# Weight transfers in twelve spaced pieces, constants between the first chunks, and earlier first evictions in an eight-core layer kernel

## The chip, the cores and the metric

The kernel runs on the 8 cores of one Trainium2 chip, as one program on all of them. Each core has TensorE (PE), VectorE (DVE), ScalarE (ACT), GpSimd (POOL) and SyncE (SP), and 16 DMA engines that bring data from HBM. The metric is the device time of the slowest core, in microseconds. The cores don't talk to each other: each computes the last 32 tokens of a causal window of its own (core c gets the first 32(c+1) tokens, right-aligned in 256 places), and all do the same amount of work.

## The reference

The program computes two layers, one behind the other, for 256 tokens of width 1024 in float32:

```python
def hybrid_layer(x, ...):
    proj = rmsnorm(x, norm_mix_g) @ w_in          # q, k, v, u_pool, gate logits: 4096 columns
    attn = moba_attention(rope(norm(q)), rope(norm(k)), v)   # 8 heads of 64
    pooled = multiscale_pool_mixer(u_pool, w_pool, pool_scale)
    x = x + (g0 * (attn @ w_branch_attn) + g1 * (pooled @ w_branch_pool)) @ w_out
    up = causal_depthwise_conv(rmsnorm(x, norm_ffn_g) @ w_up, conv_w, conv_b)
    return x + (silu(gate) * val) @ w_down

def second_block(x, c, ...):
    mod = silu(c) @ ada_w + ada_b                  # six shifts, scales, gates
    u = modulate(rmsnorm_2(x, norm_mix_g), sh_mix, sc_mix)
    p = u @ w_in
    y_conv = conformer_conv(p[..., :1024], ...)    # 31 causal taps, layer norm, silu
    y_rwkv = rwkv7_mix(p[..., 1024:], ...)         # 8 heads, state of 64 x 64
    x = x + gt_mix * (concatenate([y_conv, y_rwkv]) @ w_out)
    x = x + gt_ffn * peer_ffn(modulate(rmsnorm_2(x, norm_ffn_g), ...), w_q, sub_keys, u, v)
    return rmsnorm_2(x, final_g)
```

`peer_ffn` makes queries (`w_q`, 1024 x 2048), scores 128 x 128 product keys, and gathers the 16 best experts of each of 8 heads and token.

## The kernel before

**Chunks.** Nearly all weights come as chunks of 128 x 1024 numbers (512 KB) into a ring of four slots, `raw`. For each chunk ScalarE writes a rounded copy `w_hi` (L619) and VectorE the rest, `w_lo = raw - w_hi` (L1012); this pair of steps is called `split`. TensorE multiplies three times for each 128 x 128 tile (L1696 to L1698: high by high, high by low, low by high), so a chunk is 24 matmuls. ScalarE then evicts the tile from one of two banks (L702). SyncE (SP) issues the loads in order; the load of chunk b waits until chunk b - 4 has been split (`lo_ready`). The split of chunk j + 3 (`AHEAD`) stands in ScalarE's program ahead of the eviction of tile j, and TensorE's chunk j waits for the eviction of tile j - 2 (`tile_taken`).

**The first chunks.** SP loads chunk 0, the four parts of x, then chunks 1, 2 and so on. ScalarE's own queue loads the table of vectors `vec` (475 columns) at the start and, behind the splits of chunks 1 and 2, the kept constants (640 columns: identity, ones, iota), all other constants (3552 columns) and the pool weights. Then it squares x (L623, eight steps) for the norm. VectorE sums the squares (L1018), TensorE sums them over the partitions behind chunk 2 (L1851), and VectorE makes the factors at tile 3.

**The recurrent mixer.** After the last chunk (`chunk_used` at `CHUNKS`) the memory of `raw`, `w_hi`, `w_lo` and `x_pair` is used again as `spare`, for the output weights (eight rows of 1024 columns) and half of the query weights (four rows of 2048 columns). The other half goes to a place that is free only after the product stage. This stage (`NEUMANN`, ten steps for four pairs b) inverts the 64 x 64 triangular systems with 64 products; each is 8 matmuls of 64 x 64 (L2168, L2170), evicted by VectorE or ScalarE, and each raises `neu_prod` by one. Ahead of it stand the Gram matrices (L2110), masked by VectorE (L1381). GpSimd adds the identity to them (L1649) and then makes the 31 taps of the depthwise convolution on its own (L1658, L1667, last step L1670). TensorE sums the convolution over channels at step 7, pair 0 (`W1_AFTER`, L2144), for the layer norm. `PROD[s, b, k]` is the number of products up to that one.

Behind it come the output product (L2252), the queries (L2292), the routing, and 32 rounds of gathered experts.

Of the kernel before, what the change touches and what calls it, by code (L numbers as in the profile page):

```python
# [5 lines left out]
F32 = mybir.dt.float32  # L6
F32R = mybir.dt.float32r
U32 = mybir.dt.uint32
ACT = mybir.ActivationFunctionType
ALU = mybir.AluOpType  # L10
# [177 lines left out]
PROD, EVICTED = count_products()  # L188
FACTORS_AT, RK_AT, BONUS_READ_AT = 1, 2, 3
# [23 lines left out]
def build(nc, ins, out):  # L213

    with ExitStack() as ctx:
# [282 lines left out]
        def spare_four(n):  # L498
            return spare[:, 4 * n:4 * n + 4]

        def out_rows(k):
            return spare[:, k]
# [20 lines left out]
        def _(sp):  # L523
# [20 lines left out]

            load(W_IN, ins["w_in"], 0)
            for p in range(4):
                sp.dma_start(x_flat[:, 512 * p:512 * p + 512], xT[:, 512 * p:512 * p + 512]).then_inc(x_landed[p], 16)
            for b in range(W_OUT):
                if b:
                    load(W_IN + b, *((ins["w_in"], input_chunk(b)) if b < BRANCH else (ins["w_branch"], b - BRANCH)))  # L550
                if b in (12, 14, 16):
                    ada_load((b - 12) // 2)
                if 22 <= b < 22 + ADA_EARLY - ADA_RING:
                    ada_load(b - 22 + ADA_RING)
# [36 lines left out]
            for n in range(2):  # L591
                sp.dma_start(spare_four(n), ins["w_out2"][4 * n:4 * n + 4].rearrange("k p c -> p k c")).then_inc(S("out_landed"), 16)
            for n in range(2):
                sp.dma_start(spare_four(2 + n).rearrange("p (k a) c -> p k (a c)", a=2), ins["w_q"][2 * n:2 * n + 2].rearrange("k p c -> p k c"))\
                  .then_inc(S("query_landed0"), 16)
# [12 lines left out]
        def _(act):  # L608
# [12 lines left out]
            def square(k, dst):  # L621

                act.activation(dst[:, k], xres[:, k], ACT.Square).then_inc(S("norm_sq"), 1)  # L623
# [14 lines left out]
            act.dma_start(vec[:, :], packed).then_inc(S("vec_landed"), 16)  # L638
            act.wait_ge(S("pads_zero"), 1)
            act.activation(warm[:, :], mixb[:, 0, 0:1], ACT.Sqrt)  # L640
            split(0)
# [7 lines left out]
            act.dma_start(kept[:, :], consts[:, 0:KEPT]).then_inc(S("kept_landed"), 16)  # L649
            act.dma_start(arena[:, 0:NCONST - KEPT], consts[:, KEPT:NCONST]).then_inc(S("consts_landed"), 16)  # L650
            act.dma_start(wpool[:, :, :].rearrange("p a b -> p (a b)"), wpool_d).then_inc(S("table_landed"), 16)

            for k in range(KT):
                square(k, mixed)

# [41 lines left out]
            for j in range(32):  # L697
                split(j + AHEAD)
# [11 lines left out]
                if j == 2:  # L710
                    token_stds()
                if j == 10:
                    act.wait_ge(S("kept_landed"), 16)
                    modulation_input()
# [286 lines left out]
        def _(dve):  # L1001
# [44 lines left out]
            split(0)  # L1046
# [6 lines left out]
            split(1)  # L1053
            split(2)
# [82 lines left out]
            for j in range(32):  # L1137
# [3 lines left out]
                split(j + AHEAD)  # L1141
                if j == 3:
                    token_factors()
                if j in GATES_SCALED:
                    gates_scaled(GATES_SCALED.index(j))
                if j == 5:
                    dve.wait_ge(S("kept_landed"), 16)
                    for e in range(2):
                        own.mark(dve.tensor_tensor(pick[:, e:e + 1], ident[:, 32 * e:32 * e + 1], ident[:, 64 + 32 * e:65 + 32 * e], ALU.add))
                    own.wait()  # L1150
                    dve.sem_inc(S("picks"), 1)
                if j == 8:
                    dve.wait_ge(S("consts_landed"), 16)
# [441 lines left out]
        def _(pool):  # L1595
# [3 lines left out]
            pool.wait_ge(S("consts_landed"), 16)  # L1599
# [93 lines left out]
        def _(pe):  # L1693
# [104 lines left out]
            reduce_fresh(0, "norm_lo", 0, 1)  # L1798
# [44 lines left out]
            for j in range(32):  # L1843
# [4 lines left out]
                if j == 2:  # L1848
                    pe.wait_ge(S("kept_landed"), 16)
# [6 lines left out]
                if 5 <= j < 9:  # L1856
                    pair = j - 5
                    pe.wait_ge(S("consts_landed"), 16)
# [406 lines left out]
            pe.wait_ge(S("out_landed"), 32)  # L2265
# [48 lines left out]
            pe.wait_ge(S("query_landed0"), 32)  # L2314
# [134 lines left out]
```

## Time and profile before

| | us |
|---|---|
| median of three runs | 690.65 |
| lowest and highest of the three | 689.02, 691.12 |
| the profiled execution | 692.71 |
| its span on the slowest core (core 0) | 690.9 |
| spans of the eight cores | 681.7 to 690.9 |

| busy on core 0 | us | share of the span |
|---|---|---|
| TensorE matmuls | 568.3 | 82% |
| VectorE | 430.8 | 62% |
| ScalarE | 310.8 | 45% |
| GpSimd | 99.6 | 14% |

The page gives busy time of each engine, slices of the span, the DMA queues, the chain of work that ended last, and the costliest groups of instructions. Times in the trace are microseconds from the start of the span, durations of one instruction nanoseconds. "Issue" in the chain is time in which the engine waited for nothing that the profile shows. The trace can be asked for the stretches of the program; the rows that matter here stand below.

### The profile page before, as it was taken

Reading aid. Unit: us, or ns where it says so; the run is one execution under the profiler, and the core shown is the slowest. Engines: PE = TensorE matmul, PEld = TensorE weight load, DVE = VectorE, ACT = ScalarE, POOL = GpSimd, SP = SyncE. Lnnn points to the kernel's source line nnn. Section 1 sums busy time; section 2 is a strip of 40 time slices with the busy share of each in tenths; the row PEclk is TensorE's granted clock in tenths of the full one; section 3 lists DMA queues with packets and bytes.
Section 4 is the critical chain, followed back from the end, with each engine's and each line's share of the span. In section 5 each row is a group of like instructions: output and inputs, shape, how many; then the busy total and the mean of one; then the engine's idle time right before and its main releaser. Section 6 shows DMA issues by size and latency. Waiting matters only on the chain.

```text
span 690.9 us, 14144 instructions; the slowest of 8 cores (681.7 to 690.9 us)
## 1 busy us (share of the span) xinstructions
PE 568.3 (82%) x5810; PEld 503.2 (73%) x5810; DVE 430.8 (62%) x800; ACT 310.8 (45%) x613; POOL 99.6 (14%) x143
## 2 busy tenths in 40 slices
PE   6799999999989999999999999978669784233333
PEld 6799889999968999999999977977669742000000
DVE  4444787986737788867888668553525226855444
ACT  5544554476436666656656555663323412200001
POOL 0026900000000000000000001000780003134320
PEclk9999999999989999999999999998989968555555
DMA  8884387776692777776789743672940513999994
GB/s 250 269 244 130 116 247 241 213 245 184 186 311 97 224 240 253 240 241 210 266 257 304 232 143 101 201 223 68 309 179 4 185 62 112 313 342 343 342 342 160
DMA packets 35072, 149.06 MB, mean 216 GB/s; under 512 B 3776, under 2 KB 4160, under 8 KB 29632
## 3 DMA queue, kind: packets, MB, share of 16 engines
q1 hardware_dynamic: 29392, 110.24, 50.8%
q0 software_dynamic: 4608, 33.56, 14.3%
q10 hardware_dynamic: 1008, 4.36, 2.3%
q8 instruction: 46, 0.75, 0.4%
q14 instruction: 18, 0.15, 0.1%
HBM read 148.01 MB, written 0.13 MB: 214 GB/s over the span
## 4 chain that ended last, share of the span: by engine, by line
PE 63%; DMA 16%; DVE 9%; issue 6%; ACT 4%; SPq 0%; POOL 0%; DVEq 0%; POOLq 0%; ACTq 0%
PE bank L1696 15%; PE bank L1698 14%; PE bank L1697 14%; DMA arena<-in_uv,arena 10%; PE bank L2170 4%; DMA raw<-in_w_in 4%; DMA raw<-in_w_up 2%; ACT w_hi L619 2%; DVE w_lo L1012 1%; PE bank L1995 1%; PE bank L2335 1%; PE bank L2292 1%; PE bank L1746 1%; PE bank L2252 1%; PE bank L1736 1%
## 5 line engine op out<-in xcount | busy, mean ns | idle before, releaser
L1696 PE MATMUL bank<-x_pair,w_hi 128*128 128x256 f32 x800 | 233.1, 291 | 13.4 <-ACT arena L702 4.3
L1697 PE MATMUL bank<-x_pair,w_hi 128*128 128x256 f32 x800 | 227.5, 284 | 0.0
L1698 PE MATMUL bank<-x_pair,w_lo 128*128 128x256 f32 x800 | 227.5, 284 | 0.0
L1012 DVE TENSOR_TENSOR w_lo<-raw,w_hi 128x1024 fp32r<-128x1024 f32 x123 | 152.4, 1240 | 59.8 <-ACT w_hi L619 59.3
L1696 PEld LDWEIGHTS bank<-x_pair,w_hi 128*128 128x128 f32 x800 | 154.7, 193 | 22.7 <-issue 12.5
L1697 PEld LDWEIGHTS bank<-x_pair,w_hi 128*128 128x128 f32 x800 | 154.7, 193 | 0.1
L1698 PEld LDWEIGHTS bank<-x_pair,w_lo 128*128 128x128 f32 x800 | 154.5, 193 | 0.0
L619 ACT ACTIVATE w_hi<-raw 128x1024 fp32r<-128x1024 f32 x123 | 129.5, 1053 | 29.1 <-DMA raw<-in_w_in 16.7
L2335 PE MATMUL bank<-arena 128*32 128x256 f32 x256 | 34.4, 634 | 73.6 <-DVE arena L1564 73.6
L2335 PEld LDWEIGHTS bank<-arena 128*32 128x32 f32 x256 | 6.6, 141 | 100.8 <-DVE arena L1564 100.5
L1556 DVE SCALAR_TENSOR_TENSOR arena<-arena 128x1024 f32<-128x1024 f32 x32 | 39.3, 1228 | 42.8 <-DMA arena<-in_uv,arena 42.8
L1696 PE MATMUL bank<-f_hi,w_hi 128*128 128x256 f32 x184 | 52.4, 285 | 1.0 <-DVE f_lo L1242 1.0
L1697 PE MATMUL bank<-f_lo,w_hi 128*128 128x256 f32 x184 | 52.1, 283 | 0.0
L1698 PE MATMUL bank<-f_hi,w_lo 128*128 128x256 f32 x184 | 52.1, 283 | 0.0
L1643 POOL COPY arena<-arena 128x64 f32<-128x64 f32 x8 | 2.7, 336 | 334.1 <-DVE arena L1034 334.1
L988 ACT ACTIVATE arena<-arena 128x1 f32<-128x1 f32 x32 | 6.5, 203 | 91.4 <-DVE arena L1556 91.4
L1688 POOL DMA_INDIRECT arena<-in_uv,arena x32 | 33.7, 1053 | 70.0 <-PE bank L2335 55.6
L1230 DVE SCALAR_TENSOR_TENSOR arena<-arena,vec 128x256 f32<-128x256 f32 x44 | 21.3, 484 | 33.0 <-ACT arena L791 32.7
L2170 PE MATMUL bank<-arena 64*64 64x64 f32 x896 | 33.9, 233 | 8.6 <-issue 8.6
L2170 PEld LDWEIGHTS bank<-arena 64*64 64x64 f32 x896 | 32.1, 147 | 9.4 <-issue 9.1
L1696 PEld LDWEIGHTS bank<-f_hi,w_hi 128*128 128x128 f32 x184 | 35.3, 192 | 1.3 <-DVE f_lo L1242 1.2
L1123 DVE SCALAR_TENSOR_TENSOR arena<-arena,csil 128x1024 f32<-128x1024 f32 x28 | 35.8, 1280 | 0.1
(345 smaller groups left out, 828.2 us busy)
## 6 DMA issues: line engine op xcount, KB each, us to landing
raw<-in_w_in SPq DMA_DIRECT2D x54, 512.0 KB, 5.6
arena<-in_ada SPq DMA_DIRECT2D x48, 512.0 KB, 7.1
raw<-in_w_up SPq DMA_DIRECT2D x44, 512.0 KB, 7.0
raw<-in_w_down SPq DMA_DIRECT2D x22, 512.0 KB, 5.9
raw<-in_w_branch SPq DMA_DIRECT2D x8, 512.0 KB, 7.5
raw<-in_w_out SPq DMA_DIRECT2D x8, 512.0 KB, 4.6
spare<-in_w_out SPq DMA_DIRECT2D x2, 2048.0 KB, 14.3
spare<-in_w_q SPq DMA_DIRECT2D x2, 2048.0 KB, 25.9
```

Source lines behind the costliest of these rows:

```text
L619: act.activation(w_hi[:, s], raw[:, s], ACT.Copy).then_inc(hi_ready, 1)
L1012: dve.tensor_tensor(w_lo[:, s], raw[:, s], w_hi[:, s].bitcast(F32), ALU.subtract).then_inc(lo_ready, 1)
L1123: m = dve.scalar_tensor_tensor(acc, place, csil[:, k:k + 1], acc, ALU.mult, ALU.add)
L1230: own.mark(dve.scalar_tensor_tensor(cv[:, h], upad[:, h, 1:257], tap[1], cv[:, h], ALU.mult, ALU.add))
L1556: dve.scalar_tensor_tensor(dots_out[:, i % 2], uv[:, i % UV_RING, 0:D], 1.0, u_rows, ALU.mult, ALU.mult, accum_out=dots[:, i:i + 1])\
L1688: pool.indirect_dma_start(uv[:, i % UV_RING], None, ins["uv"], bass.IndirectOffsetOnAxis(expert[:, i:i + 1], 0))\
L1696: pe.matmul(o, w, xh, start=start, stop=False, skip_group_check=True)
L1697: pe.matmul(o, w, xl, start=False, stop=False, skip_group_check=True)
L1698: return pe.matmul(o, wl, xh, start=False, stop=stop_, skip_group_check=True)
L1736: m = pe.matmul(ada_bank(g)[r, :], c_wide[:, k], place[:, e * 512:e * 512 + 512], start=k < 2, stop=k >= KT - 2)
L2170: m = pe.matmul(o, MAT[lhs][rc, b, u], C("eye64")[rc] if rhs == "turn" else MAT[rhs][rc, b, u], start=True, stop=True)
L2335: m = pe.matmul(z_bank[OWN * q:OWN * q + OWN], placed[:, i % 2], uv[:, i % UV_RING, D + q * QCOLS:D + q * QCOLS + QCOLS], start=i == 0, st ...
```

## The change

At the start, the eight first columns of `vec` (the gain of the norm) are loaded alone on ScalarE's queue. The rest, the constants and the pool weights go into SP's queue, in seven pieces between chunks 1 and 7. The waits of their readers change to fit. Chunk 0 is split in two halves of 512 columns, and TensorE starts on the first. ScalarE evicts tiles 0 and 1 ahead of the splits of chunks 3 and 4, and the squares go behind these evictions in two fours. VectorE splits chunks 3 and 4 ahead of its sum of squares. The norm's matmuls go from tile 2 to 4, ScalarE's square roots from 2 to 4, VectorE's factors from 3 to 5.

After the last chunk, the output weights go out as eight transfers of 512 KB instead of two of 2048, and the first query weights as four of 1024 KB instead of two of 2048. The first two are issued at once; each other one waits until the product stage has come to a certain count.

```diff
+def products_before(piece):
+    return 1 + max(PROD.values()) * piece // 16
...
             for b in range(W_OUT):
+                if b == 2:
+                    sp.dma_start(vec[:, KT:], packed[:, KT:]).then_inc(S("kept_landed"), 16)
+                if b == 4:
+                    sp.dma_start(kept[:, :], consts[:, 0:KEPT]).then_inc(S("kept_landed"), 16)
+                if b == 4:
+                    const_load(("head", "same_token"), S("head_landed"))
+                if b == 5:
+                    const_load(("rot", "sin"), S("consts_landed"))
+                if b == 6:
+                    const_load(("inv_count",), S("consts_landed"))
+                if b == 7:
+                    const_load(("causal",), S("consts_landed"))
+                    sp.dma_start(wpool[:, :, :].rearrange("p a b -> p (a b)"), wpool_d).then_inc(S("table_landed"), 16)
...
             sp.wait_ge(chunk_used, CHUNKS)
-            for n in range(2):
-                sp.dma_start(spare_four(n), ins["w_out2"][4 * n:4 * n + 4].rearrange("k p c -> p k c")).then_inc(S("out_landed"), 16)
-            for n in range(2):
-                sp.dma_start(spare_four(2 + n).rearrange("p (k a) c -> p k (a c)", a=2), ins["w_q"][2 * n:2 * n + 2].rearrange("k p c -> p k c"))\
-                  .then_inc(S("query_landed0"), 16)
+            for k in range(KT):
+                if k >= 2:
+                    sp.wait_ge(S("neu_prod"), products_before(k - 2))
+                sp.dma_start(out_rows(k), ins["w_out2"][k]).then_inc(S("out_landed"), 16)
+            for k in range(4):
+                sp.wait_ge(S("neu_prod"), products_before(KT - 2 + 2 * k))
+                sp.dma_start(query_rows_at(k).rearrange("p a c -> p (a c)"), ins["w_q"][k]).then_inc(S("query_landed0"), 16)
...
-            act.dma_start(vec[:, :], packed).then_inc(S("vec_landed"), 16)
+            act.dma_start(vec[:, 0:KT], packed[:, 0:KT]).then_inc(S("vec_landed"), 16)
...
-            split(0)
+            act.wait_ge(landed[0], 16)
+            own.mark(act.activation(w_hi[:, 0, 0:512], raw[:, 0, 0:512], ACT.Copy))
+            act.activation(w_hi[:, 0, 512:1024], raw[:, 0, 512:1024], ACT.Copy).then_inc(hi_ready, 1)
...
             for j in range(32):
-                split(j + AHEAD)
+                if j >= 2:
+                    split(j + AHEAD)
                 act.wait_ge(chunk_used, j + 1)
...
                 m.then_inc(S("tile_taken"), 1)
-                if j == 2:
+                if j == 0:
+                    split(AHEAD)
+                if j < 2:
+                    for k in range(4 * j, 4 * j + 4):
+                        square(k, mixed)
+                if j == 1:
+                    split(1 + AHEAD)
+                if j == 4:
+                    act.wait_ge(S("kept_landed"), 32)
                     token_stds()
...
-            split(1)
-            split(2)
+            for b in range(1, 5):
+                split(b)
             sum_squares(0, mixed)
...
-                split(j + AHEAD)
-                if j == 3:
+                if j >= 2:
+                    split(j + AHEAD)
+                if j == 5:
                     token_factors()
...
-            pool.wait_ge(S("consts_landed"), 16)
+            pool.wait_ge(S("head_landed"), 16)
+            pool.wait_ge(S("consts_landed"), 48)
...
-            reduce_fresh(0, "norm_lo", 0, 1)
+            pe.wait_ge(S("dve_step"), 2)
+            for k in range(KT):
+                if k == 4:
+                    pe.wait_ge(lo_ready, 1)
+                pe.wait_ge(S("norm_lo"), k + 1)
...
-                if j == 2:
-                    pe.wait_ge(S("kept_landed"), 16)
+                if j == 4:
+                    pe.wait_ge(S("kept_landed"), 32)
                     pe.wait_ge(S("norm_sum"), 1)
...
-            pe.wait_ge(S("out_landed"), 32)
+            pe.wait_ge(S("out_landed"), 16 * KT)
...
-            pe.wait_ge(S("query_landed0"), 32)
+            pe.wait_ge(S("query_landed0"), 64)
```

With 64 products, the counts waited for are 1, 5, 9, 13, 17 and 21 for output rows 2 to 7, and 25, 33, 41 and 49 for the four query transfers.

SP's queue at the start, before (a row is one instruction, `x9` nine alike; `in_consts` are the constants, `in_vec` the vectors, `in_xT` is x):

```order
L532 DMA raw<-in_w_in 128x1024
L547 DMA xres<-in_xT 128x512 x4
L532 DMA raw<-in_w_in 128x1024 x3
L532 DMA raw<-in_w_in 128x1024 [waits lo_ready] x9
L543 DMA arena<-in_ada 128x1024
```

and now:

```order
L558 DMA xres<-in_xT 128x512 x4
L537 DMA raw<-in_w_in 128x1024
L561 DMA vec<-in_vec 128x467
L537 DMA raw<-in_w_in 128x1024 x2
L563 DMA kept<-in_consts 128x640
L554 DMA arena<-in_consts 128x1504
L537 DMA raw<-in_w_in 128x1024 [waits lo_ready]
L554 DMA arena<-in_consts 128x640
L537 DMA raw<-in_w_in 128x1024 [waits lo_ready]
L554 DMA arena<-in_consts 128x1024
L537 DMA raw<-in_w_in 128x1024 [waits lo_ready]
L554 DMA arena<-in_consts 128x384
```

The vectors now stand behind chunk 1, and the constants and pool weights in pieces ahead of chunks 4 to 7, where before only chunks stood.

ScalarE from the split of chunk 2 to the eviction of tile 2 (`w_hi<-raw` a split, `arena<-bank` an eviction, `arena<-xres` a square), before:

```order
L619 ACTIVATE w_hi<-raw 128x1024 [waits landed2]
L649 DMA kept<-in_consts 128x640
L650 DMA arena<-in_consts 128x3552
L651 DMA arena<-in_w_pool 128x512
L623 ACTIVATE arena<-xres 128x256 x8
L619 ACTIVATE w_hi<-raw 128x1024 [waits landed3]
L702 ACTIVATE arena<-bank 128x256 [waits chunk_used]
L619 ACTIVATE w_hi<-raw 128x1024 [waits chunk_used,landed0]
L702 ACTIVATE arena<-bank 128x256 [waits chunk_used]
L717 ACTIVATE arena<-arena 128x512 [waits tile_taken]
L619 ACTIVATE w_hi<-raw 128x1024 [waits chunk_used,landed1]
L702 ACTIVATE arena<-bank 128x256 [waits chunk_used]
```

and now:

```order
L645 ACTIVATE w_hi<-raw 128x1024 [waits landed2]
L724 ACTIVATE arena<-bank 128x256 [waits chunk_used]
L645 ACTIVATE w_hi<-raw 128x1024 [waits landed3]
L649 ACTIVATE arena<-xres 128x256 x4
L724 ACTIVATE arena<-bank 128x256 [waits chunk_used]
L649 ACTIVATE arena<-xres 128x256 x4
L645 ACTIVATE w_hi<-raw 128x1024 [waits chunk_used,landed0]
L747 ACTIVATE arena<-arena 128x512 [waits tile_taken]
L645 ACTIVATE w_hi<-raw 128x1024 [waits chunk_used,landed1]
L724 ACTIVATE arena<-bank 128x256 [waits chunk_used]
```

The first two evictions moved ahead of the squares and the splits of chunks 3 and 4; the third still stands behind the split of chunk 5 (`landed1`).

SP's queue after the last chunk, before:

```order
L592 DMA spare<-in_w_out 128x4x1024 [waits chunk_used]
L592 DMA spare<-in_w_out 128x4x1024
L594 DMA spare<-in_w_q 128x2x2048 x2
L599 DMA arena<-in_w_q 128x2048 [waits neu_prod]
L599 DMA arena<-in_w_q 128x2048 x2
```

and now (output rows 0 and 1 stand ahead of these):

```order
L618 DMA spare<-in_w_out 128x1024 [waits neu_prod] x6
L621 DMA spare<-in_w_q 128x2048 [waits neu_prod] x4
L625 DMA arena<-in_w_q 128x2048 [waits neu_prod]
L625 DMA arena<-in_w_q 128x2048 x2
```

Ten of the twelve transfers now wait for a count of products; the last three rows' loads still wait for all 64.

## Rows read from the trace of the kernel before

**Rows 1.** Spans and clocks of all cores.
```profile
core 0: 690.9 us, clock 0.891
...
core 3: 688.9 us, clock 0.889
...
core 7: 689.9 us, clock 0.888
```

**Rows 2.** Timeline of ScalarE, 0 to 90 us: start, duration, line, in brackets idle before.
```profile
16.31 2.57 ACT L623 ACTIVATE arena<-xres 128x256 f32<-128x256 f32 x8 [0.62 <-issue]
...
19.73 0.36 ACT L702 ACTIVATE arena<-bank 128x256 f32<-128x256 f32 x1
...
28.44 1.06 ACT L619 ACTIVATE w_hi<-raw 128x1024 fp32r<-128x1024 f32 x1 [6.46 <-DMA raw<-in_w_in]
```

**Rows 3.** Timeline of TensorE's matmuls, 0 to 66 us.
```profile
20.14 0.39 PE L1696 MATMUL bank<-x_pair,w_hi 128*128 128x256 f32 x1 [1.49 <-ACT arena L702]
...
29.82 0.39 PE L1696 MATMUL bank<-x_pair,w_hi 128*128 128x256 f32 x1 [2.80 <-ACT arena L702]
...
36.49 0.36 PE L1696 MATMUL bank<-x_pair,w_hi 128*128 128x256 f32 x1
```

**Rows 4.** SyncE's timeline at 22.7 us, and DMA issues there: KB, us to landing.
```profile
22.72 0.33 SPq L532 DMA_DIRECT2D raw<-in_w_in  x1
...
raw<-in_w_in SPq DMA_DIRECT2D x1, 512.0 KB, 9.5
```

**Rows 5.** Windows: length, busy PE, PEld, DVE, ACT, POOL, PEclk, DMA share, GB/s.
```profile
24.00:28.00 4.00, 3.03 (x25) 2.82 (x24) 0.00 (x0) 0.00 (x0) 0.00 (x0) 1.00 0.90 302
28.00:32.00 4.00, 2.18 (x18) 2.18 (x19) 1.23 (x1) 2.98 (x6) 0.45 (x1) 1.00 0.78 267
```

**Rows 6.** Chain of work that ended last, 470 to 575 us: start, us, what.
```profile
485.97 3.64 issue
...
494.57 2.62 issue
...
501.07 3.28 issue
...
507.94 2.67 issue
...
512.37 6.89 PE bank L2170 x170
...
520.48 4.68 PE bank L2170 x160
```

**Rows 7.** DMA issues of 478 to 483 us; the instruction queue in 488 to 520 us.
```profile
spare<-in_w_q SPq DMA_DIRECT2D x2, 2048.0 KB, 25.9
...
q8 instruction: 5, 0.08, 1.0%
```

**Rows 8.** Windows of the product stage, columns as in rows 5.
```profile
502.00:508.00 6.00, 3.59 (x126) 3.51 (x126) 1.40 (x4) 1.54 (x4) 5.45 (x14) 1.00 0.99 360
508.00:514.00 6.00, 3.39 (x67) 3.39 (x68) 1.15 (x3) 0.38 (x1) 5.53 (x14) 0.64 0.23 90
...
520.00:526.00 6.00, 5.92 (x196) 5.79 (x194) 3.65 (x9) 2.65 (x7) 0.00 (x0) 1.00 0.03 5
```

**Rows 9.** Last convolution step, then L2144, cores 0, 3, 7 in turn: ns, starts.
```profile
L1670 POOL TENSOR_TENSOR arena<-arena,vec x1: 403/403/403, 517.3 to 517.3; 128x128 f32<-128x128 f32 x1
...
L2144 PE MATMUL bank<-arena,kept x8: 276/276/297, 526.3 to 527.1; 128*128 128x32 f32 x8
...
L1670 POOL TENSOR_TENSOR arena<-arena,vec x1: 400/400/400, 520.7 to 520.7; 128x128 f32<-128x128 f32 x1
...
L2144 PE MATMUL bank<-arena,kept x8: 276/276/297, 523.6 to 524.4; 128*128 128x32 f32 x8
...
L1670 POOL TENSOR_TENSOR arena<-arena,vec x1: 401/401/401, 521.7 to 521.7; 128x128 f32<-128x128 f32 x1
...
L2144 PE MATMUL bank<-arena,kept x8: 276/276/297, 528.2 to 529.0; 128*128 128x32 f32 x8
```

More of the change, by code:

```diff
@@ L543, in ada_load, with const_load @@
                 sp.dma_start(place, ins["ada"][n]).then_inc(slot_landed[s], 16)
+            def const_load(names, landed_):
+                a = CAT[names[0]]
+                end = CAT[names[-1]] + dict(CONSTS)[names[-1]]
+                sp.dma_start(arena[:, a - KEPT:end - KEPT], consts[:, a:end]).then_inc(landed_, 16)
             load(W_IN, ins["w_in"], 0)
@@ L648, in _ @@
             split(2)
[L649 to L654, printed above, removed]
             def token_stds():
@@ L709, in _ @@
                 m.then_inc(S("tile_taken"), 1)
-                if j == 2:
+                if j == 0:
[7 more added lines that the diff above has]
+                    act.wait_ge(S("kept_landed"), 32)
                     token_stds()
                 if j == 10:
-                    act.wait_ge(S("kept_landed"), 16)
+                    act.wait_ge(S("kept_landed"), 32)
                     modulation_input()
@@ L1045, in _ @@
             rstd_, y_ = rstd, mixed
-            split(0)
+            dve.wait_ge(S("act_step"), 1)
+            own.mark(dve.tensor_tensor(w_lo[:, 0, 0:512], raw[:, 0, 0:512], w_hi[:, 0, 0:512].bitcast(F32), ALU.subtract))
+            dve.wait_ge(hi_ready, 1)
+            dve.tensor_tensor(w_lo[:, 0, 512:1024], raw[:, 0, 512:1024], w_hi[:, 0, 512:1024].bitcast(F32), ALU.subtract).then_inc(lo_ready, 1)
             dve.wait_ge(S("vec_landed"), 16)
@@ L1146, in _ @@
                 if j == 5:
-                    dve.wait_ge(S("kept_landed"), 16)
+                    dve.wait_ge(S("kept_landed"), 32)
                     for e in range(2):
@@ L1152, in _ @@
                 if j == 8:
-                    dve.wait_ge(S("consts_landed"), 16)
+                    dve.wait_ge(S("consts_landed"), 48)
                 if j == 9:
@@ L1796, in _ @@
                 pe.matmul(bank[6][:, 0:TOK], mixb[:, 0, 0:P], mixb[:, 0], start=True, stop=True)
-            reduce_fresh(0, "norm_lo", 0, 1)
+            pe.wait_ge(S("dve_step"), 2)
[3 more added lines that the diff above has]
+                pe.wait_ge(S("norm_lo"), k + 1)
+                c = slice(k * P, k * P + P)
+                m = three(bank[0][:, 0:TOK], w_hi[:, 0, c], w_lo[:, 0, c], x_hi[:, k], x_lo[:, k], k == 0, k == KT - 1)
+            m.then_inc(chunk_used, 1)
             def score(h):
@@ L1857, in _ @@
                     pair = j - 5
-                    pe.wait_ge(S("consts_landed"), 16)
+                    pe.wait_ge(S("head_landed"), 16)
                     pe.wait_ge(S("qk_sq"), pair + 1)
```

## The prediction, made before the change was run

> **What bounds the kernel now.** I read the span of each core first, since the time is that of the slowest one [rows 1]: core 0 sets the end at 690.9 us, core 7 is 1.0 us behind it and core 3 2.0 us. So a gain that one core has and another lacks is worth only what the slowest core keeps. The profiled run took 692.71 us, which is 1.8 us around its span and 2.06 us above the median of 690.65; I work out differences inside the trace and take them off the median.
>
> Then I followed the chain of work in the two stretches that the diff touches. In the first, TensorE waits for evictions and these for weights. ScalarE takes tile 0 only at 19.73, because eight squares (16.31, 2.57 us) and the split of chunk 3 stand ahead of it [rows 2]; TensorE sat 1.49 us for it. It evicts tile 2 after the split of chunk 5, whose weights landed at 28.44, after 6.46 us of waiting [rows 2]. TensorE starts chunk 4 at 29.82 after 2.80 us idle [rows 3], and from there runs without a gap: chunk 6 starts at 36.49 [rows 3]. Chunk 5 was late because 1776 KB of constants on ScalarE's queue (128 x 3552 columns) ran beside it, and the DMA engines were busy 0.90 and 0.78 of this time [rows 5].
>
> In the second stretch, from 484 us on, the chain has four gaps called issue: 3.64, 2.62, 3.28 and 2.67 us, 12.2 us together [rows 6]. In them TensorE waits for no semaphore. They fall while the four 2 MB transfers are in flight: the two of query weights needed 25.9 us to land (median) [rows 7]. At 502 to 508 us the DMA engines are 0.99 busy; at 520 to 526, at 0.03, TensorE is busy 5.92 of 6.00 us with 196 records and no gap [rows 8]. In 488 to 520 us the instruction queue moved only 0.08 MB in 5 packets, 16 KB each, at 1.0% of 16 engines times 32 us, so 1.0 us each [rows 7]. Between two gaps TensorE runs some 126 matmul records (126 in 502 to 508 [rows 8]), each with its weight load, about as many instructions each time, as if one packet fed them. I read the gaps as the fetch of TensorE's next 16 KB of instructions, standing behind weight packets.
>
> A gap also costs clock. The granted clock was 0.64 in 508 to 514 (part of it at 1.2, the rest at 2.4 GHz) and 1.00 in 520 to 526 [rows 8]; a record of L2170 took 6.89/170 = 40.5 ns from 512.37 on, where the clock was low, and 4.68/160 = 29.3 ns from 520.48 on [rows 6].
>
> **First part: constants in pieces, evictions early.** Sizes (128 partitions x columns x 4 B) from the order rows. Ahead of chunk 7's weights stand, in both versions, the same 7709.5 KB: vectors 237.5, x 1024, eight chunks 4096, constants 2096, pool weights 256. Chunk 7's load was issued at 22.72 and needed 9.5 us [rows 4], so it landed at 32.2. Nothing is taken away, so I leave that at 32.2. What changes is the order. Chunk 5 is now complete after 5725.5 KB, 1984 KB earlier. That is 2.03 MB at 302 and 267 GB/s [rows 5], some 7.2 us: it lands at 25.0, not 28.4. Chunk 6 (960 KB earlier than chunk 7) lands at 28.8. Split, eviction and start took 29.82 - 28.44 = 1.4 us [rows 2, 3].
> Chunk 4: 25.0 + 1.4 = 26.4 (before 29.82). A chunk is 2.9 us (24 matmuls, 0.12 us apart) and the norm's matmuls, now behind chunk 4, 0.9. Chunk 5: 30.2, where chunk 6's landing also allows it (28.8 + 1.4). Then 2.9 and 0.8 for the head sums: chunk 6 at 33.9; chunk 7's landing allows 33.6. Before: 36.49. Gain 2.6 us; I take **2.4**.
> Ahead of that TensorE gains 1.5 us at tile 0 (the squares are moved behind the evictions) and some at the half-chunk start, but all of it ends at the wait for chunk 5's landing; it is counted at nothing. Bounds: if chunk 7 lands at 35.1 instead of 32.2, the gain is 0, and beyond that a loss; if chunk 5 lands at 24.1 and nothing holds TensorE behind it, it is 3.4. SP's wait for a free ring slot now holds the constants queued behind it too, but the DMA engines have a backlog of several transfers then, which hides it. VectorE's token factors move from tile 3 to 5, 2.1 us of work, and are first needed at tile 8, some 10 us later: nothing. GpSimd waits for three constant pieces instead of one, at about 30.7 instead of 28.3; its next work needs tile 8 at 47: nothing.
>
> **Second part: twelve spaced transfers.** Two of 512 KB go out at once, six more after products 1, 5, 9, 13, 17, 21 of 64, and four of 1024 KB after 25, 33, 41, 49. A product is 8 matmuls with two records each, 16 x 29.3 ns = 0.47 us, so four products last 1.9 us and a 512 KB transfer at 330 GB/s 1.6 us: DMA is still 0.85 busy, but at most one transfer stands ahead of a fetch. Before, the gaps ended 7 us apart (489.61, 497.19, 504.35, 510.61) [rows 6]; 128 records last 3.75 us. With 1.0 us for the packet and 1.6 or 3.2 us of queue, a fetch takes between some 2.6 and 5 us; a remaining gap is 0 to 1.3 us, at most 5 us together over four blocks, perhaps 2. The weights are needed at 552 and 564, 20 us after the last of these transfers: nobody waits for them.
> So TensorE alone would be 12.2 - 2 + 2.8 (10 us at the low clock, 1 - 29.3/40.5 = 0.28 of them lost) = 13 us earlier at step 7 of the 64-product stage. It can't be: there L2144 sums the convolution, which GpSimd makes meanwhile in 31 taps, ending at 517.3 + 0.4 = 517.7 on core 0; L2144 starts at 526.3 [rows 9]. GpSimd's start hangs on VectorE's masks, ahead of the first gap, so it stays. Gain on core 0: 8.6 us at most. On core 3 the convolution ends at 521.1 and L2144 starts at 523.6: **2.5** at most; on core 7 it is 528.2 - 522.1 = 6.1 [rows 9].
> What is late next is thus GpSimd, and TensorE's idle time moves from four gaps into one wait of 4 to 6 us. After a gap the clock was low for some 3 to 7 us, 0.28 of it lost: 1 to 1.9 us. I charge **1.5**.
>
> A rule against this change: the Trainium skill (DMA: Bandwidth & Descriptors, Bandwidth) says that transfers should be at least 1 MiB to reach 75% of peak. The 512 KB loads of this kernel's rings and their neighbours move 267 to 302 GB/s [rows 5], and nobody waits for these pieces, so even a quarter off their rate would change no term.
>
> **The sum.** Core 0: -2.4 - 8.6 + 1.5 = -9.5. Core 3: -2.4 - 2.5 + 1.5 = -3.4, from 688.9 to 685.5, and core 7, -2.4 - 6.1 + 1.5, from 689.9 to 682.9. Core 3 is now the slowest, 5.4 us under 690.9. That gives 690.65 - 5.4 = 685.2; which core has the bad luck differs from run to run, so I say **685.0**.
>
> **Rivals.**
> (1) The gaps stay, since spaced transfers at 0.85 duty still stand ahead of most fetches, or since the gaps are not fetches. For it: the duty. Against it: gap-free work as soon as DMA is idle. Then TensorE reaches L2144 at most 1 to 2 us earlier and the first part's 2.4 is left: 690.65 - 3.4 = 687.2.
> The Trainium skill (Runtime: NRT & Kernel Launch, Instruction fetch mechanics) gives 16 KiB blocks of 256 instructions and calls the cost of crossing one "mostly hidden"; the packets and the spacing here agree with the block, and the 12.2 us speak against hidden. If they were hidden, this rival would hold.
> (2) The early lead is lost, because one queue serves constants and chunks more slowly. Chunk 7 would have to land after 35.1. Only the second part stays, on core 3 -2.5 + 1.5 = -1.0, from 688.9 to 687.9, 3.0 under 690.9: 687.7.
> (3) Slower: the clock. TensorE idles 4 to 6 us in one piece at L2144; if the low clock then holds from 518 until the output products at 553 - 5 = 548, 26 to 30 us, it loses 0.28 of them, 8 us, more than core 3's 4.9: 690.65 - 4.9 + 8 = 693.8. It decides from 17 us of low clock; the lows seen here last up to 7.
> (4) Both parts fail, or gain what one run differs from another: 690.
>
> **Chances.** Forecast (682.5 to 687) 0.62; rival 1: 0.15; rival 2: 0.08; rival 3: 0.05; rival 4: 0.10. A measurement of this kernel tells 0.3% (2.07 us) from no change. Faster by more: 0.62 + 0.15 + 0.08 less a little where they end near 688.6, 0.83. Within: 0.11. Slower: 0.06. The range reaches down to the case that all cores gain like core 0 less the clock (690.65 - 9.5 = 681.2) and a bit more for a fast stream, 680.5, and up past rivals 1 and 2 to 689.0.
>
> **What would show it.** Chunk 4 starting at 26 to 27 and chunk 6 at about 34 on core 0; chunk 5's weights at 25. Issue gaps between 484 and 516 of under 4 us in sum. TensorE's idle time ahead of the convolution's sum put down to GpSimd, 3 to 6 us, with a low clock behind it. A conv sum 33 to 34 us after the first product group on every core. I am wrong if the gaps stay near 7 us apart, if chunk 6 starts after 36, or if the low clock runs on to 548.

## The result, and the profile after

The changed kernel took 685.14 us (median of 6 runs, 682.74 to 685.87) beside 690.93 for the kernel before in the same comparison, a ratio of 0.9899 (95% interval 0.9874 to 0.9925). In a later comparison it was 685.1 beside 692.88, ratio 0.9885 (0.9859 to 0.9911). So it gains 1.0 to 1.2%, and 685.0 was forecast. The profiled run took 684.95, its span is 683.1. Some executions of any version fall in a slower state of the chip, with a lower clock on one or both halves of the cores; every time, ratio and trace here is of executions outside it.

Spans after, which answer to [rows 1]:

```profile
core 0: 677.9 us, clock 0.899
...
core 3: 683.1 us, clock 0.893
...
core 7: 674.3 us, clock 0.903
```

Core 3 is the slowest, as the working had it. That is partly luck: in the other five executions the slowest was core 1, 2, 7, 4 and 4. Core 0 lost 13.0 us, core 3 lost 5.8 and core 7 lost 15.6, more than the 9.5, 3.4 and 7.0 worked out. The mean of the eight spans went from 686.3 to 677.7.

**The first part.** ScalarE on core 0, which answers to [rows 2] (start, duration, line, idle before):

```profile
18.19 1.32 ACT L649 ACTIVATE arena<-xres 128x256 f32<-128x256 f32 x4
...
25.32 1.06 ACT L645 ACTIVATE w_hi<-raw 128x1024 fp32r<-128x1024 f32 x1 [0.66 <-DMA raw<-in_w_in]
...
28.24 1.06 ACT L645 ACTIVATE w_hi<-raw 128x1024 fp32r<-128x1024 f32 x1 [1.59 <-DMA raw<-in_w_in]
...
31.06 1.06 ACT L645 ACTIVATE w_hi<-raw 128x1024 fp32r<-128x1024 f32 x1 [0.82 <-DMA raw<-in_w_in]
```

Chunks 5, 6 and 7 landed at 25.3, 28.2 and 31.1; forecast were 25.0, 28.8 and 32.2. TensorE on the same core, in place of [rows 3]:

```profile
16.05 0.58 PE L1731 MATMUL bank<-x_pair,w_hi 128*128 128x256 f32 x1 [2.36 <-DVE w_lo L1042]
...
31.18 0.36 PE L1731 MATMUL bank<-x_pair,w_hi 128*128 128x256 f32 x1
...
34.94 0.36 PE L1731 MATMUL bank<-x_pair,w_hi 128*128 128x256 f32 x1
```

Chunk 5 starts at 31.18 and chunk 6 at 34.94, 1.0 us later than forecast, and there is no idle time at all ahead of them: TensorE was still at work on the chunks before them when their weights were there. The windows say why (columns as in [rows 5]):

```profile
16.00:18.00 2.00, 1.95 (x9) 1.95 (x10) 0.90 (x2) 1.99 (x3) 0.00 (x0) 0.50 1.01 290
...
20.00:22.00 2.00, 2.00 (x12) 2.00 (x11) 0.00 (x0) 0.42 (x2) 0.00 (x0) 0.50 1.06 354
```

After the 2.36 us of waiting that end at 16.05 TensorE ran at 1.2 GHz (0.50) until 22, 9 to 12 matmuls in 2 us and not the 18 or 19 of full clock. On core 0 its own speed bounds it, not the weights. Core 3 shows the same. On the other six cores TensorE still waits for ScalarE's eviction, and starts chunk 4 at 25.5 to 26.7, about the 26.4 of the forecast.

In the kernel before some cores had the low clock behind the long wait for chunk 5 instead. Core 3 before:

```profile
32.00:34.00 2.00, 2.00 (x11) 2.00 (x11) 0.94 (x2) 1.74 (x3) 0.00 (x0) 0.50 0.79 279
34.00:36.00 2.00, 2.00 (x12) 2.00 (x11) 2.00 (x4) 1.16 (x2) 0.00 (x0) 0.50 0.57 217
```

On core 3 that is gone: its first head sums went from 39.7 to 33.3 us, 6.4 us earlier, and the eight cores now start them at 32.3 to 34.9, not 33.5 to 39.7. Cores 2, 4 and 6 of the changed kernel still had the low level for 3.4 us behind their wait for the eviction at 26 us.

**The second part.** The chain of work that ended last, on core 0, in place of [rows 6] (start, us, what):

```profile
490.43 0.60 issue
...
494.62 1.85 issue
...
498.03 5.97 PE bank L2213 x170
...
505.63 1.31 issue
...
535.29 2.69 issue
537.98 0.59 PE bank L2289 x7
```

Of 12.2 us of gaps some 3.8 are left up to the convolution's sum at 513.2 (0.60, 1.85 and 1.31). Another gap, of 2.69 us, stands at 535.29, in the products of the last state (L2289). The kernel before had one of 1.29 us there, at 548.23 (L2246). Windows of core 0 and, last, of core 3 (as [rows 8]):

```profile
496.00:502.00 6.00, 5.53 (x139) 5.54 (x141) 1.70 (x4) 1.27 (x4) 5.53 (x14) 0.72 0.68 184
502.00:508.00 6.00, 4.69 (x157) 4.61 (x153) 3.31 (x8) 1.04 (x3) 5.45 (x14) 1.00 0.66 231
...
514.00:520.00 6.00, 6.00 (x195) 5.76 (x195) 1.82 (x5) 2.13 (x5) 1.04 (x1) 1.00 0.50 178
```

```profile
514.00:520.00 6.00, 4.64 (x78) 4.13 (x80) 0.42 (x1) 0.43 (x2) 1.05 (x3) 0.72 0.44 167
```

DMA issues of 470 to 520 us and the instruction queue (as [rows 7]): columns are count, KB, us to landing; packets, MB, share.

```profile
q8 instruction: 9, 0.15, 1.2%
...
spare<-in_w_out SPq DMA_DIRECT2D x8, 512.0 KB, 4.9
spare<-in_w_q SPq DMA_DIRECT2D x4, 1024.0 KB, 6.1
```

The convolution on cores 0 and 3 (as [rows 9]), with core 3's wait:

```profile
L1702 POOL TENSOR_TENSOR arena<-arena x30: 451/456/458, 486.5 to 512.1; 128x128 f32<-128x128 f32 x30
...
L2187 PE MATMUL bank<-arena,kept x8: 276/276/297, 513.2 to 514.0; 128*128 128x32 f32 x8
```

```profile
L1702 POOL TENSOR_TENSOR arena<-arena x30: 451/454/458, 488.6 to 514.3; 128x128 f32<-128x128 f32 x30
...
  POOL arena L1705: 1.7, 1
```

On both the sum starts 1.1 us behind the start of GpSimd's last tap step (GpSimd's bias step, L1705, stands between them), so the cap is reached, but the wait put down to GpSimd is 1.7 us on core 3 and none on core 0. From the first Gram product to the sum it is 33.6 or 33.7 us on five cores, which is this cap, or next to it, and 34.6 to 35.7 on the other three, where TensorE comes later than GpSimd.

**All cores and all runs in one table.** Each number is the mean over the eight cores of one profile, in us: start of the first head sums; first Gram product to the convolution's sum; issue gaps of 0.5 us or more in that stretch; the sum to the first query product. The ratio is to the kernel before, with its interval.

```
                head   Gram to   issue   sum to
run             sums   conv sum  gaps    query    ratio
before          36.4   39.8      9.5     36.9     1
after           33.8   34.1      5.8     38.1     0.9899 (0.9874 to 0.9925)
after_again     33.7   34.3      6.1     38.1     0.9885 (0.9859 to 0.9911)
first_only      33.5   40.2      9.5     36.6     0.9967 (0.9947 to 0.9986)
second_only     36.3   33.8      6.0     37.8     0.9920 (0.9903 to 0.9938)
cut_unspaced    33.6   39.9      9.7     38.6     0.9952 (0.9921 to 0.9983)
short_conv      33.8   33.7      6.0     38.2     0.9895 (0.9863 to 0.9927)
late_short      33.3   27.3      0.6     41.5     (one run)
shifted         36.0   37.3      6.1     36.7     (one run)
taps_ahead      33.8   33.2      5.8     37.9     0.9888 (0.9861 to 0.9915)
spread_taps     33.6   30.8      2.8     39.7     0.9850 (0.9815 to 0.9884)
hold            33.4   34.6      6.7     35.6     0.9858 (0.9832 to 0.9884)
spread_hold     33.7   31.5      3.8     37.1     0.9864 (0.9830 to 0.9898)
evict_late      33.4   34.1      5.3     38.8     0.9896 (0.9862 to 0.9930)
```

The head sums are the first sums of squares per head (L1905), the Gram products stand at L2153, the convolution's sum at L2187 and the query products at L2335. So on the mean of the cores the change gains 2.6 us at the head sums and 5.7 between the first Gram product and the convolution's sum, and gives 1.2 back behind it.

### The profile page after: what moved, and what is told of

It reads as the page before. It is cut to its first block, busy times and chain, and to the rows that moved or that the text cites. A ratio compares the mean times of both kernels' runs of the same rounds, so it can differ in the third digit from the quotient of the medians.

```text
span 683.1 us, 14161 instructions; the slowest of 8 cores (671.0 to 683.1 us)
## 1 busy us (share of the span) xinstructions
PE 568.5 (83%) x5810; PEld 503.1 (74%) x5810; DVE 430.6 (63%) x801; ACT 310.5 (45%) x614; POOL 103.2 (15%) x143
## 4 chain that ended last, share of the span: by engine, by line
PE 61%; DMA 14%; DVE 10%; issue 5%; POOL 4%; ACT 4%; SPq 0%; ACTq 0%; DVEq 0%; POOLq 0%
PE bank L1731 15%; PE bank L1732 15%; PE bank L1733 15%; DMA arena<-in_uv,arena 10%; DMA raw<-in_w_in 2%; POOL arena L1702 2%; POOL arena L1693 2%; ACT w_hi L645 2%; DMA raw<-in_w_up 2%; DVE w_lo L1042 1%; PE bank L2378 1%; PE bank L2335 1%; PE bank L2038 1%; PE bank L1781 1%; PE bank L2213 1%
## 5 line engine op out<-in xcount | busy, mean ns | idle before, releaser
L1723 POOL DMA_INDIRECT arena<-in_uv,arena x32 | 37.3, 1165 | 64.7 <-PE bank L2378 50.4
L1264 DVE SCALAR_TENSOR_TENSOR arena<-arena,vec 128x256 f32<-128x256 f32 x44 | 21.3, 484 | 33.3 <-ACT arena L821 33.0
L2213 PE MATMUL bank<-arena 64*64 64x64 f32 x896 | 31.3, 221 | 5.4 <-issue 3.8
L1732 PEld LDWEIGHTS bank<-f_lo,w_hi 128*128 128x128 f32 x184 | 35.3, 192 | 0.0
```

The costliest lines, as they stand in the source:

```text
L1264: own.mark(dve.scalar_tensor_tensor(cv[:, h], upad[:, h, 1:257], tap[1], cv[:, h], ALU.mult, ALU.add))
L1723: pool.indirect_dma_start(uv[:, i % UV_RING], None, ins["uv"], bass.IndirectOffsetOnAxis(expert[:, i:i + 1], 0))\
L1732: pe.matmul(o, w, xl, start=False, stop=False, skip_group_check=True)
L2213: m = pe.matmul(o, MAT[lhs][rc, b, u], C("eye64")[rc] if rhs == "turn" else MAT[rhs][rc, b, u], start=True, stop=True)
```

## The experiments

**Each part alone.** first_only puts the four 2 MB transfers back:

```diff
-            for k in range(KT):
-                if k >= 2:
-                    sp.wait_ge(S("neu_prod"), products_before(k - 2))
-                sp.dma_start(out_rows(k), ins["w_out2"][k])...
+            for n in range(2):
+                sp.dma_start(spare_four(n), ins["w_out2"][4 * n:4 * n + 4]...)...
```

> The changed kernel with its second part undone: output and query weights again in four 2 MB transfers, all queued at once; the constants in pieces and the early evictions stay. Theory (the two parts add up, the second one is the larger): TensorE starts its first head sums at 33 to 35 us as in the changed kernel, the four gaps called issue are back, 10 to 13 us in sum between 484 and 516, and the convolution's sum starts 36 to 42 us after the first Gram product, as before. About 2.5 us faster than the kernel before, 688 us. Rival (the gaps had nothing to do with the second part): the convolution's sum starts 33 to 35 us after the first Gram product here too, and the time is 685.

Ratio 0.9967: faster by 0.33% or 2.3 us. Head sums start at 33.5 us on the mean and the gaps are back with 9.5 us, a little under the 10 to 13 of the forecast: the theory holds. second_only is the kernel before with the second part of the diff alone.

> The kernel before with only the twelve spaced transfers. Theory: the convolution's sum starts 33.5 to 35.5 us after the first Gram product on every core, since GpSimd's convolution then sets it; the first head sums stay at 33.5 to 39.7 us and differ between cores. The slowest core gains what its slack at the convolution's sum was, 3 to 5 us: 686 to 688 us. Rival (the two parts help each other, since the evening out of the cores by the first part is what lets the second count): about 689 us.

Ratio 0.9920, 5.5 us. The sum starts 33.6 to 35.0 us after the Gram product on every core. 0.9967 times 0.9920 is 0.9887, between the two results for both (0.9899 and 0.9885): the parts add up, and the second is the larger.

**Size or spacing.** cut_unspaced keeps the twelve transfers and drops the waits between them:

```diff
-                if k >= 2:
-                    sp.wait_ge(S("neu_prod"), products_before(k - 2))
...
-                sp.wait_ge(S("neu_prod"), products_before(KT - 2 + 2 * k))
```

> The changed kernel with its twelve transfers, but without the waits for TensorE's products between them, so all 8 MB are queued at once, in pieces of 512 KB and 1 MB. Theory (what stalls TensorE is that a fetch of its instructions stands behind queued weights): four gaps as before, 9 to 13 us in sum, the convolution's sum 36 to 42 us after the first Gram product, about 688 us, like the changed kernel with four transfers. Rival (the size of one transfer is what counts): the gaps are as in the changed kernel, 3.5 to 6.6 us in sum, and the time is 685.

There are 9.7 us of gaps, and the sum starts 39.9 us after the Gram product, like with the four large transfers; the ratio, 0.9952, and that of first_only, 0.9967, have intervals that overlap. Core 0's chain:

```profile
482.53 5.37 issue
...
493.59 0.97 issue
...
498.50 3.28 issue
...
506.87 0.94 issue
```

So the cut into pieces does nothing to the gaps by itself; the spacing does it.

**Are the gaps instruction fetches?** Two tests. shifted adds 64 instructions to TensorE's program ahead of the Gram products of the kernel before:

```diff
+            for _ in range(16):
+                pe.matmul(bank[4][:, 0:OWN], C("head"), ident[:, 0:OWN], start=True, stop=True)
```

> The kernel before with 32 records of extra matmuls and their 32 weight loads, 64 instructions, just ahead of the Gram products; their result is never read. Theory (each gap is the fetch of the next 16 KB, 256 instructions, of TensorE's program): the first gap comes 32 records earlier, after some 72 of the 122 Gram records and not after 104, and the next ones each 128 records later again, so they too stand 32 records earlier in the stage. Rival (the gaps go by time or by the state of the transfers): they stay at about the same time behind the first transfers, and after 104 Gram records or at no fixed record.

Counted in matmul records from the first Gram product, the gaps stand at these records (a few records are missing in every trace, so the step between them is 126 or 127 and not 128):

```
before           105  232  358  484    (the same on every core that has the gap)
shifted               201  327  453    (the same on every core that has the gap)
after            104       358  484  610  735  861
```

Every gap moved by 31 records, for 32 records and 32 weight loads added, while its time moved with the core's own progress. The rival, gaps that go by time, is out. The chain of core 2 in shifted:

```profile
496.38 2.19 issue
...
503.72 1.66 issue
...
509.15 2.53 issue
```

The gap expected after some 72 Gram records did not show, although the DMA engines were full there (a share of 0.97 to 1.08 from 488 to 492 us on core 0). The packet for that place started 4.9 us after the place before it was crossed (481.72 and 486.62 on core 0), but the 128 records between the two places took 7.5 us, with the added matmuls and long ones ahead of them, so it came in time.

The trace also shows the fetches themselves, as packets of 16 KB on the instruction queue q8. Nearly always one packet starts between one of these places and the next. In the fourteen traces 407 gaps of 0.5 us or more stand between the first Gram product and the convolution's sum, and each ends 1.0 to 1.6 us (median 1.4) after such a packet has ended. On core 0 of the kernel before the packets start at 487.25, 494.79, 501.92 and 508.37 and last 0.88 to 1.11 us; the gaps end at 489.62, 497.19, 504.35 and 510.61. What grows under load is the time from the crossing of one place to the start of the packet for the next: 0.5 to 1.5 us in late_short (below), where the DMA engines are idle, up to 4.3 in the changed kernel and up to 5.7 in the kernel before. The records between two places last some 3.6 us, so a packet that starts late leaves TensorE without instructions.

The gap at L2289 is of the same kind: it stands at record 1491 (1492 before), eleven blocks behind record 104, and in shifted it moved to 1460.

late_short takes the weights out of the stretch: 15 of the 31 taps are left out (GpSimd is early), and all twelve transfers wait for product 64.

```diff
+            sp.wait_ge(S("neu_prod"), max(PROD.values()))
             for k in range(KT):
-                if k >= 2:
-                    sp.wait_ge(S("neu_prod"), products_before(k - 2))
```

> The changed kernel with 16 of the 31 convolution taps (15 are left out), and with all twelve transfers of output and query weights held back until TensorE has made its 64 products; its whole time says little. Theory (fetches of instructions stand behind weights in the DMA engines, and nothing else stalls TensorE there): with idle DMA engines no issue gap of 0.5 us or more between the first Gram product and the convolution's sum, which starts 27 to 28.5 us after it, not 33 to 34, and the clock is full throughout. Rival (the gaps are part of TensorE's program at these places): 5 us of gaps remain and the sum starts 33 us after.

The sum starts 27.0 to 27.8 us after the Gram product on all eight cores (forecast 27 to 28.5), with 0.6 us of gaps on the mean: one of 1.0 to 1.3 us on four cores, where none was forecast, and none on the other four. The query products wait for the late weights, so the whole took 691.3 us. Core 0, DMA share in the last column but one:

```profile
490.00:496.00 6.00, 6.00 (x223) 6.00 (x219) 3.79 (x10) 2.70 (x8) 5.45 (x14) 1.00 0.01 3
496.00:502.00 6.00, 6.00 (x217) 6.00 (x213) 3.36 (x8) 2.10 (x6) 5.44 (x14) 1.00 0.02 5
```

So the gaps come at fixed places of the program, where its next 16 KB begin, and nearly all of them only while weights are in flight. The exception is the gap at record 104 on four cores, at a DMA share of 0.02: there too the packet came late (it started at 482.41 on core 0, and the gap ended at 484.94), and why is open. Of the cost of crossing such a block the Trainium skill (Runtime: NRT & Kernel Launch, Instruction fetch mechanics) says that it is "mostly hidden"; this run agrees, with 0.6 us over seven blocks while the DMA engines are idle, and the kernel before, with 9.5 us, does not while they are full.

**What does GpSimd cost now?** short_conv is the changed kernel with 16 of 31 taps (15 are left out):

```diff
+            SHORT_TAPS = 16
-            for j in range(2, CONV_TAPS + 1):
+            for j in range(2, SHORT_TAPS + 1):
```

> The changed kernel with 16 of the 31 taps of the convolution, 15 are left out, so GpSimd is done some 13 us earlier. Theory (GpSimd's convolution is what TensorE waits for at the convolution's sum in the changed kernel): TensorE reaches that sum 28 to 31 us after the first Gram product, not 33.6, without an idle time put down to GpSimd, and the time falls by 2 to 5 us, to 680 to 683. Rival (TensorE is no more than 1 us late there): within 1 us of the changed kernel, 684 to 685.

GpSimd starts its last step 14.6 us before the sum, and the sum starts 33.7 us after the Gram product, 0.4 us earlier than in the changed kernel; the ratio, 0.9895, is the same. The theory fell: TensorE reaches the sum hardly before GpSimd does. taps_ahead confirms it without leaving anything out, by starting the taps before the identity additions:

```diff
-            for b in range(4):
-                pool.wait_ge(S("gram_masked"), 4 * (b // 2) + 1 + b % 2)
-                pool.tensor_tensor(R_[:, b], DU[:, b], eye, ALU.add)...
...
+                if j == TAPS_AHEAD:
+                    for b in range(4):
+                        identity(b)
```

> The changed kernel with the first eight tap steps of GpSimd's convolution ahead of its four identity additions, not behind them, so that it uses the time in which it waits for the masks: the convolution ends some 8 us earlier. By the run with 16 taps TensorE is hardly later for GpSimd: the convolution's sum starts 32.8 to 34.5 us after the first Gram product, and the time is 684 to 686, that of the changed kernel within 1 us. Rival (what was early with 16 taps was its own luck and the convolution holds TensorE on most cores): 682 to 683. Third case: the identity additions come later than VectorE needs them, which costs up to 2 us.

The convolution's last step starts 7.8 us ahead of the sum, the sum is 33.2 us behind the Gram product, the ratio 0.9888. So GpSimd costs 0.4 to 1 us between the Gram product and the sum, and nothing that shows in the time.

**Are the early evictions worth anything?** evict_late undoes ScalarE's order in the first part alone:

```diff
+            for k in range(KT):
+                square(k, mixed)
             for j in range(32):
-                if j >= 2:
-                    split(j + AHEAD)
+                split(j + AHEAD)
```

> The changed kernel with ScalarE's evictions back where they were: all eight squares ahead of tile 0, and chunks 3 and 4 split before tiles 0 and 1 are evicted; the constants in pieces, VectorE's order and the twelve transfers stay. Theory (TensorE's start of chunks 4 to 6 hangs on the landing of chunks 5 to 7, and the early evictions end at the same wait): the first head sums start at 33 to 35 us as in the changed kernel, mean 33.5 to 34.1, and the time is within 1 us of it, 684 to 686. Rival (the early evictions carry the lead): the head sums start at 35 to 37 us on the mean, and the time is 687 to 688.

Ratio 0.9896 and head sums at 33.4 us on the mean: nothing is lost. The lead comes from the rest of the first part. That it is the constants in pieces, as counted, fits the landings; the half chunk, VectorE's order and the later norm were not tried apart.

**Can the rest be had?** spread_taps is taps_ahead with sixteen 512 KB transfers, one for each five products:

```diff
+            for i in range(16):
+                if i >= 13:
+                    sp.wait_ge(S("neu_prod"), max(PROD.values()))
+                elif i:
+                    sp.wait_ge(S("neu_prod"), 1 + 5 * (i - 1))
```

> The run with the taps ahead, and the 8 MB cut into sixteen transfers of 512 KB, one for each five products instead of each four, the last three behind product 64. Theory (what is left of the gaps comes from the share of time in which the DMA engines are busy): the sum of the gaps up to the convolution's sum falls from 3.5 to 6.6 us to 2 to 4, the sum starts 31 to 32.5 us after the first Gram product, and the time is 682 to 684. Rival (the last transfers now run into the next loads and the query weights come late, or the gap ahead of the last state's products grows by what the others lose): 685 to 686.

The gaps fall to 2.8 us, as expected, and the sum to 30.8 us, a little further, but the stretch behind it grows from 37.9 to 39.7. The time is 683.08 us beside 684.81 of taps_ahead in the same comparison, with intervals that overlap. hold goes after that one: the three 1 MB query loads behind product 64 wait until the products of the last state (L2289) are made:

```diff
-            sp.wait_ge(S("neu_prod"), max(PROD.values()))
+            sp.wait_ge(S("m_prod"), 8)
             for k in (4, 5, 6):
```

> The changed kernel, but the three 1 MB transfers of query weights behind product 64 are held back until TensorE has made the products ahead of the last state. Theory (the 2 to 2.7 us issue gap among those products is again a fetch behind these transfers, and the low clock of the next 4 to 6 us comes from it): that gap falls below 0.5 us, and the time from the convolution's sum to the first query product from 38.1 us in the mean of the cores to 35 to 36; 682 to 683.5 us. Rival (the held weights land too late for the second half of the query products, needed some 3 us after the first): the gap goes but the query products stall as long, 685.

Idle time at L2289 put down to issue, core 0 of the changed kernel and then of hold. The view adds up the idle time ahead of weight loads and ahead of matmuls, so 5.8 us stand for one gap, 2.80 us ahead of the load and 2.69 ahead of its matmul, and a short one of 0.33:

```profile
  issue: 5.8, 3
```

```profile
L2289 PE MATMUL bank<-arena x16: 218/218/267, 539.0 to 539.5; 64*64 64x64 f32 x16
...
  issue: 0.3, 1
```

In hold the matmuls have no such gap on any core, against 1.0 to 2.7 us in the changed kernel, mean 2.2. The sum to the query product takes 35.6 us and not 38.1, the ratio is 0.9858. On the same chip the changed kernel had 0.9885; that is 682.97 against 685.1 us, with intervals that overlap, so this is likely and not shown in the time. Core 0's chain ends this stretch in a new wait, which the rival named: the last query load lands 11.1 us after its issue. spread_hold has both.

> The run with sixteen spread transfers and the taps ahead, with the same hold. Theory: the convolution's sum 30.5 to 31 us after the first Gram product as there, and 35.5 to 36.5 us more to the first query product, not 39.7: 680 to 681.5 us. Rival (query weights late): 683.

The sum is 31.5 us behind the Gram product, the query product 37.1 behind the sum, the ratio 0.9864: neither reaches its forecast, and the two don't add up. What takes the difference is open. after_again is the changed kernel once more, for the comparison.

> The changed kernel once more, beside the other two: its ratio to the kernel before as measured, 0.987 to 0.993, so that the two versions with a hold can be set against it on the same chip.

## Why the prediction came out as it did

The time was forecast to 0.1 us, but that is luck: it came from terms whose errors cancel. Inside the traces the slowest core fell from 690.9 to 683.1 us, 7.8 and not 5.4, and the profiled run of the kernel before lay 1.8 us above its median, that of the changed kernel 0.2 under it.

- **The constants in pieces.** The landings were forecast to within 1.1 us. Counted were 2.4 us on core 0, and chunk 6 gained 36.49 - 34.94 = 1.55. What failed is "Chunk 4: 25.0 + 1.4 = 26.4": TensorE was at 1.2 GHz from 16 to 22 and got there at 27.5 (24 matmuls of 0.12 us ahead of the norm's, which start at 30.39). The mean of all cores, 2.6 us at the head sums, agrees with 2.4 in size alone. Not foreseen was that three cores (3, 5 and 7) had lost several us to the low clock there and got them back: core 3, which the sum gave 2.4 us, gained 6.4.
- **Early evictions at nothing.** This was right, as evict_late shows.
- **The gaps are fetches, and spacing removes them.** The mechanism was right (shifted, late_short, cut_unspaced), and the 13 us that TensorE alone would gain have their base in the 27.3 us of late_short, against 42.1 - 12.2 - 2.8 = 27.1 worked out for core 0. Mis-sized was what remains: "perhaps 2" us were 3.8 on core 0 and 5.8 on the mean, above the bound of 5. The step behind it, "at most one transfer stands ahead of a fetch", was wrong. 512 KB take 4.9 us to land and 1 MB 6.1, not 1.6 and 3.2, and even a 512 KB transfer issued with none before it in flight took 3.78 us (core 0, 483.09). So up to three are between issue and landing at once: on core 0 they were issued at 486.04, 487.91 and 489.77, and the first landed at 490.90. The stretch also has seven places where a block begins, and not the four that the sum took, and the spaced transfers reach over all of them. Core 0's 12.2 us of gaps were also the worst of eight; the mean was 9.5. Of the signs named, the sum 33 to 34 us behind the Gram product held on five cores of eight, and gaps under 4 us in sum held on core 0, not on the mean.
- **GpSimd as the cap.** The cap of 8.6 us on core 0 and 2.5 on core 3 was met by gains of 8.4 and 2.3. But TensorE, with more gaps left than I took, gets there at about the same time: the wait of 4 to 6 us was 0 to 1.7, and short_conv and taps_ahead price it at 0.4 to 1 us. "What is late next is thus GpSimd" holds by a hair only.
- **The clock charge of 1.5.** It was taken for every core, and the low clock came behind the sum on one: core 3, where it was 0.72 in 514 to 520 after the wait of 1.7 us. On core 0 it stands at 1.00 there. (In second_only it came on three cores, 0.55 to 0.72 in the 6 us behind the sum, which is part of the 0.9 us that this run has more than before in the stretch.) 1.2 us were lost on the mean all the same, mostly 22 us later, at the gap ahead of L2289, which the working had not looked at. Ahead of its matmuls this gap grew from 1.2 us (mean over the cores) to 2.2, and on core 0 the clock was 0.50 in 538 to 542. cut_unspaced has 2.7 us there, first_only and second_only 1.3 each. So it grows where the first part and the twelve transfers come together and with neither alone, and why is open. The loads in flight there are the same three in all of them, landing in 8.1 to 9.4 us on the mean.
- **The rivals.** Gaps that stay fell with the 33.6 to 35.7 us on all cores (36.0 to 42.1 before); of the low clock until 548 there is only the piece behind L2289; the early lead is kept. The rule that transfers should be at least 1 MiB (the Trainium skill, DMA: Bandwidth & Descriptors, Bandwidth) changed nothing here: the smaller transfers were in place long before their use (on core 0 the last output weights at 499.7 and the last of these query weights at 518.8 us, used from 540.9 and 551.2 on).

## What to carry to other kernels

Where an engine shows "issue" gaps at a fixed number of its own instructions apart, count them: if a shift of the program moves them, and each ends just behind a packet of the instruction queue, they are fetches, and a large prefetch in flight at that time is what delays them. Space such prefetches by the consumer's progress, since cutting them up alone did nothing to the gaps here, and look at every later transfer that falls on the same long program. Take the price of a queue from how long its transfers took to land, not from bytes over rate, and take a stall from all cores, not from the slowest.

## What was not expected of the hardware

- With the DMA engines idle seven block crossings cost 0.6 us in sum on the mean (late_short); with 8 MB queued each one that shows costs 0.7 to 5.7 us (the kernel before and cut_unspaced). Even at a DMA share of 0.58 to 0.78 (the changed kernel, core 0, 490 to 514 us) 3.8 us remain there, and 5.8 on the mean of the cores.
- 2.36 us of waiting at the start were followed by 6 us of TensorE at 1.2 GHz on core 0, which cost that core its lead over the weights; a wait of 3.46 us had the same effect on core 3 of the kernel before, 15 us later. The wait alone does not decide: of two cores of the changed kernel that waited 2.19 us at the start, core 5 ran at the low level behind it and core 6 did not.
